# Starting the first half of an output projection inside the attention that feeds it, with a third pair of weight places

### What does this kernel compute?

```python
def second_block(x, norm_g, w_in_a, sinks_a, w_in_b, w_out, final_g):
    B, S, _ = x.shape
    cos, sin = rope_tables(S)
    h = x
    for i in range(DEPTH_2):
        hn = rmsnorm_2(h, norm_g[i])
        j = i // N_MIXERS
        if i % N_MIXERS == 0:
            q, k, v, z = split_proj(hn, w_in_a[j], N_KV_A)
            q, k = apply_rope(q, cos, sin), apply_rope(k, cos, sin)
            o = sliding_window_sink_attention(q, k, v, sinks_a[j])
        else:
            q, k, v, z = split_proj(hn, w_in_b[j], N_KV_B)
            q, k = apply_rope(q, cos, sin), apply_rope(k, cos, sin)
            o = moba_attention(q, k, v)
        o = o.reshape(B, S, MIX_WIDTH) * jax.nn.silu(z)
        h = h + o @ w_out[i]
    return rmsnorm_2(h, final_g)
```

### What was edited?

Two of the four chunks of `o` are begun inside the woven part. When all of z is done, VectorE and ScalarE split the first three loads of `o` and gate blocks 0 to 3, then 4 and 5; TensorE adds k = 0..3 and then 4, 5 of chunk 0, then of chunk 1. The weave's ratio goes from 26:16 to 26:19. After the attention, blocks 6 and 7 are gated, chunks 0 and 1 are finished with k = 6, 7, and chunks 2 and 3 follow whole. A third pair of places (4, over memory that is free by then) is added for `o`, whose four loads use pairs 4, 0, 1, 4. The first two loads of what follows the layer are both split before the residual of the last chunk. Within a group of gates, VectorE gates the next block before it writes the low part of the one before.

```diff
-        self.WH, self.WL = [self.R_(4 * j, 2) for j in range(4)], [self.R_(4 * j + 2, 2) for j in range(4)]
+        self.WH, self.WL = [self.R_(u, 2) for u in (0, 4, 8, 12, 12)], [self.R_(u, 2) for u in (2, 6, 10, 14, 16)]
...
+            over_pairs(0, 1)
             columns("qa%d" % l, src, 0, 256)
...
+            over_pairs(4, 0, 1, 4)
             columns("o%d" % l, A["w_out_2"][l], 0, 1024)
...
+        if q == at["o0"]:
+            return [self.dve.val(("final1", "o", 7))]
...
TensorE:
                 yield from self.t_proj(e, "z" + n, 4, H, ready, DB, lambda c: [(dve, ("scaled", "z" + n, c))])
+                for c in range(2):
+                    for ks in ((0, 1, 2, 3), (4, 5)):
+                        o_part(c, ks)
+                        yield
+            gated = self.halves("gated" + n)
+
+            def o_part(c, ks):
+
+                q = self.at["o" + n] + c
+                if ks[0] == 0:
+                    self.o_free[c] = self.take(DB.next(), ("o" + n, c), *self.by_dve("o" + n)(c))
+                wp, b = both(self.pair_w(q), k_), self.where["o" + n, c]
+                for i in range(2):
+                    for k in ks:
+                        for w in self.Tw.new(*self.o_free[c], dve.val(("lo", q, k // 4)), *gated(k)):
+                            e.wait_ge(*w)
+                        m = self.t_three(e, self.ps[:, b, i * T:(i + 1) * T], both(wp, lambda v: v[:, k, i * P:(i + 1) * P]),
+                                         both(both(self.zp, F), lambda v: v[:, k, :]), k == 0 and i == 0, k == 7)
+                        if i == 1 and k % 4 == 3:
+                            m.then_inc(*self.pe.inc(("used", q, k // 4), *([("ps", "o" + n, c)] if k == 7 else [])))
...
-                  dense_z(), 26, 16)
+                  dense_z(), 26, 19)
             self.end(self.pe, "att" + n)
-            after = "final2" if l else "norm21"
-            run(self.t_proj(e, "o" + n, 4, both(self.zp, F), self.halves("gated" + n), Ring(0, 1, 3, 4), self.by_dve("o" + n),
-                            lambda: self.t_rms(e, after, self.B(9), Ring(2 if l else 7), range(6), last=False)))
+            after, OR = "final2" if l else "norm21", Ring(3, 4)
+            o_part(0, (6, 7))
+            o_part(1, (6, 7))
+            for c in (2, 3):
+                run(self.t_fm(e, "o" + n, c, self.at["o" + n] + c, both(self.zp, F), gated, OR, self.by_dve("o" + n),
+                              (lambda: self.t_rms(e, after, self.B(9), Ring(2 if l else 7), range(6), last=False)) if c == 3 else None))
...
VectorE (ScalarE alike, with a_ahead and a_split):
                 silu_last("z" + n, 3)
+                self.v_ahead(e, self.at["o" + n])
+                for fs in ((0, 1, 2, 3), (4, 5)):
+                    gated(fs)
+                    yield
+                self.v_ahead(e, self.at["o" + n] + 1)
+                yield
+                yield
+
+            def gated(fs):
+                def rest(f):
+                    for w in self.Vw.new(self.act.val(("gated" + n, "h", f))):
+                        e.wait_ge(*w)
+                    e.tensor_tensor(F(self.zp[1])[:, f, :], F(self.qb)[:, f, :], f_(F(self.zp[0])[:, f, :]), ALU.subtract).then_inc(*dve.inc(("gated" + n, "l", f)))
+                for f in fs:
+                    q = F(self.qb)[:, f, :]
+                    for w in self.Vw.new(self.act.val(("att" + n, "o", f)), dve.val(("out", "z" + n, f // 2))):
+                        e.wait_ge(*w)
+                    e.scalar_tensor_tensor(out=q, in0=q, scalar=0.5, in1=F(self.zb)[:, f, :], op0=ALU.mult, op1=ALU.mult).then_inc(*dve.inc(("z", n, f)))
+                    if f > fs[0]:
+                        rest(f - 1)
+                rest(fs[-1])
...
-                  dense_z(), 26, 16)
+                  dense_z(), 26, 19)
             self.end(dve, "att" + n)
-            for f in range(8):
...
+            gated((6, 7))
...
             def chunk(e, name, c):
-                residual(e, name, c)
                 if c:
                     gained(c - 1)
+                if c == 3:
+                    self.v_ahead(e, self.at["ffn00.in"] if l else self.at["qa1"])
+                residual(e, name, c)
             run(self.v_proj(e, "o" + n, 4, chunk))
             self.end(dve, "layer" + n)
             gained(3)
-            second = (self.at["ffn00.in"] + 1) if l else self.at["k1"]
-            self.v_lo(e, second, 0)
-            self.v_lo(e, second, 1)
-            self.v_next = second + 1
```

More of the change, by code:

```diff
@@ L1979, in dense_z @@
                 yield from self.a_proj(e, "z" + n, 4, tanh_z)
+                self.a_ahead(e, self.at["o" + n])
+                for fs in ((0, 1, 2, 3), (4, 5)):
+                    gated(fs)
+                    yield
+                self.a_ahead(e, self.at["o" + n] + 1)
+                yield
+                yield
+            def gated(fs):
+                self.a_split(e, "gated" + n, self.qb, self.zp, lambda f: [dve.val(("z", n, f))], fs)
             weave(self.a_attention(e, "att" + n, 8, l == 0, 2, self.a_pv_pair("att" + n, lambda i: F(self.qb)[:, i, :]), True),
-                  dense_z(), 26, 16)
+                  dense_z(), 26, 19)
             self.end(act, "att" + n)
-            self.a_split(e, "gated" + n, self.qb, self.zp, lambda f: [dve.val(("z", n, f))])
+            gated((6, 7))
             after, hi = ("final2", self.H3[0]) if l else ("norm21", self.H[0])
@@ L1993, in chunk @@
                     gained(c - 1)
+                if c == 3:
+                    self.a_ahead(e, self.at["ffn00.in"] if l else self.at["qa1"])
             run(self.a_proj(e, "o" + n, 4, chunk))
@@ L1996, in a_second @@
             gained(3)
-            second = (self.at["ffn00.in"] + 1) if l else self.at["k1"]
-            self.a_hi(e, second, 0)
             self.a_sqrt_table(e)
-            self.a_hi(e, second, 1)
-            self.a_next = second + 1
         self.end(act, "final2")
@@ L3247, in begin @@
         self.a_next = self.v_next = 0
-        self.bank_free = [()] * 8
+        self.bank_free, self.o_free = [()] * 8, {}
         self.mix_places()
```

### What did one profiled run look like?

The page is one execution under the profiler, slowest core; times in us unless marked ns, Lnnn a source line. Parts: engine busy times, 40 slices in busy tenths (PEclk is TensorE's granted clock), DMA queues, the critical chain, the costliest instruction groups (busy, mean ns, idle before and its releaser), DMA issues.

```text
span 2807.2 us, 37710 instructions
## 1 busy us (share of the span) xinstructions
PE 2352.6 (84%) x16488; PEld 1678.4 (60%) x16488; DVE 1230.8 (44%) x1752; ACT 931.9 (33%) x1521; POOL 61.0 (2%) x36
## 2 busy tenths in 40 slices
PE   8999998656666565656789899999999999988998
PEld 8897784111211121111569778888788888867787
DVE  5567552000000010100376655577655557744654
ACT  5556541000000000000355544345443444633442
POOL 0000010000000000000000000000000000032000
PEclk9999999787877888787899999999999999999999
DMA  7553469999999999999624265565554653402552
GB/s 236 171 157 117 139 218 386 428 428 427 428 428 428 427 428 428 428 428 428 234 91 136 95 206 180 195 225 182 193 180 166 220 198 119 158 33 78 183 192 91
DMA packets 248213, 695.45 MB, mean 248 GB/s; under 512 B 11600, under 2 KB 191056, under 8 KB 221552
## 3 DMA queue, kind: packets, MB, share of 16 engines
q1 hardware_dynamic: 245744, 679.15, 63.8%
q0 software_dynamic: 2016, 13.67, 1.3%
q10 hardware_dynamic: 288, 0.22, 0.0%
HBM read 691.95 MB, written 1.05 MB: 247 GB/s over the span
## 4 chain that ended last, share of the span: by engine, by line
PE 57%; DMA 30%; DVE 8%; ACT 3%; issue 1%; POOL 0%; DVEq 0%; ACTq 0%
PE ps L569 15%; PE ps L571 15%; PE ps L570 15%; DMA af<-in_w_exp_up 13%; DMA af<-in_w_exp_gate 7%; DMA af<-in_w_exp_down 7%; DVE ar L542 2%; PE ps L1630 2%; PE ps L2555 1%; DMA af<-in_w_in_a 1%; PE ps L864 1%; PE ps L1660 1%; ACT af L1044 1%; PE ps L2153 1%; DVE af L1080 1%
## 5 line engine op out<-in xcount | busy, mean ns | idle before, releaser
L569 PE MATMUL ps<-ar 128*128 128x512 f32 (+2 forms) x2648 | 929.9, 351 | 28.4 <-DVE ar L542 8.6
L570 PE MATMUL ps<-ar 128*128 128x512 f32 (+2 forms) x2648 | 911.7, 344 | 0.0
L571 PE MATMUL ps<-ar 128*128 128x512 f32 (+2 forms) x2648 | 911.5, 344 | 0.0
L542 DVE TENSOR_TENSOR ar<-af,ar 128x1024 fp32r<-128x1024 f32 x516 | 604.3, 1222 | 293.5 <-ACT ar L531 293.4
L569 PEld LDWEIGHTS ps<-ar 128*128 128x128 f32 x2648 | 505.6, 191 | 106.5 <-issue 11.6
L531 ACT ACTIVATE ar<-af 128x1024 fp32r<-128x1024 f32 x516 | 511.3, 1048 | 173.5 <-PE ps L571 151.0
L571 PEld LDWEIGHTS ps<-ar 128*128 128x128 f32 x2648 | 505.6, 191 | 59.3
L570 PEld LDWEIGHTS ps<-ar 128*128 128x128 f32 x2648 | 506.2, 191 | 55.8 <-issue 0.2
L1630 PE MATMUL ps<-af 128*32 128x512 f32 x2048 | 333.5, 786 | 227.5 <-DMA af<-in_w_exp_up 124.2
L1630 PEld LDWEIGHTS ps<-af 128*32 128x32 f32 x2048 | 64.7, 128 | 482.0 <-DMA af<-in_w_exp_up 198.8
L1793 DVE TENSOR_TENSOR af<-af,ps 128x512 f32<-128x512 f32 x16 | 11.0, 688 | 542.5 <-ACT af L1698 542.5
(11 more groups left out here) (308 smaller groups left out, 1635.7 us busy)
## 6 DMA issues: line engine op xcount, KB each, us to landing
af<-in_w_exp_gate SPq DMA_DIRECT2D x64, 2048.0 KB, 41.5
af<-in_w_exp_up SPq DMA_DIRECT2D x64, 2048.0 KB, 40.7
af<-in_w_exp_down SPq DMA_DIRECT2D x64, 2048.0 KB, 41.2
af<-in_ffn_w_in SPq DMA_DIRECT2D x88, 1024.0 KB, 5.8
af<-in_ffn_w_out SPq DMA_DIRECT2D x44, 1024.0 KB, 5.2
af<-in_w_in SPq DMA_DIRECT2D x34, 1024.0 KB, 5.3
af<-in_sgu_w_in SPq DMA_DIRECT2D x16, 1024.0 KB, 6.9
af<-in_w_out SPq DMA_DIRECT2D x12, 1024.0 KB, 5.2
```

What stands on the lines that cost most here:

```text
L542: e.tensor_tensor(self.WL[load.pair][:, c], self.base(i)[:, c], f_(self.WH[load.pair][:, c]), ALU.subtract).then_inc(*self.dve.inc(("lo", ...
L569: e.matmul(o, lh, rh, start=start, stop=False, skip_group_check=True)
L570: e.matmul(o, lh, rl, start=False, stop=False, skip_group_check=True)
L571: return e.matmul(o, ll, rh, start=False, stop=stop, skip_group_check=True)
```

### What were the times without the change?

| what | us |
|---|---|
| median of three runs | 2810.97 |
| lowest and highest | 2805.08, 2814.04 |
| the profiled execution | 2809.21, span 2807.2 |
| TensorE matmul busy | 2352.6 (84%) |
| VectorE busy | 1230.8 (44%) |
| ScalarE busy | 931.9 (33%) |
| gates of the attention's output, layer 0 | first at 1470.0 |
| gates of the attention's output, layer 1 | last at 1604.5 |

### What was expected?

TensorE was taken to bound most of the second block's attention, not its end. Net 5 to 6 us a layer plus 1 to 2 us from the earlier split made 13 us off 2811: 2798 us, range 2788 to 2808.

### Faster or slower?

New time over old: 1.0034, so close to no change.

The changed kernel takes 2818.68 us (2816.87 to 2821.71) against 2810.97 us before, each the median of 7 runs; the ratio is 1.0034, 95% interval 1.0024 to 1.0043. It is slower by 7 to 12 us, where 13 us less was forecast. The profiled execution took 2819.82 us, its span 2817.8 us. (Later experiments ran beside the kernel before on chips where that took 2804 to 2806 us, so they are compared by their ratio to it.)

The account below looks back on a forecast made before the run.

Parts of the forecast that it names:

- TensorE bounds the kernel through most of the attention, not at its end.: Second block's attention: TensorE busy for all of 1440 to 1450, but only 5.47 us of 1460 to 1470.
- The attention ends 4 to 6 us later.: End of each layer's attention: gates and load splits added to VectorE there delay it by 4 to 6 us.
- 5 us of gates and the splits: VectorE inside the attention: six blocks to gate, 5 us with low parts, and two more load splits, 2.27 us each.
- The projection behind it is 10 to 11 us shorter.: Output projection after each attention: 10 to 11 us shorter, leaving net 5 to 6 us a layer.
- the hole: Attention's end: TensorE partly idle, some 7 us idle and 5 us of lost clock in a layer, 12 together.
- The third pair gives 1 to 2 us more.: Next stage's second load, at 1631.11: split before the last chunk is done, saving 1 to 2 us more.
- one split of 1.23 us: Split of the next stage's second load, on the chain at 1631.11, in front of a stretch at clock 0.66.
- The way to the other side: Attention: added VectorE work, about 10 us a layer, and TensorE's in-order waits outweigh the gain; about 2818 us, slower 0.06.
- The forecast's 0.25 us for the lower: Attention's end, 1460 to 1480: time the forecast gave one matmul at a clock of 0.51.

### Why was the prediction wrong?

The forecast was 2798 us (2788 to 2808), 13 us less than before; the changed kernel took 2818.68 us against 2810.97.

**The main cause of the measured outcome** is where the new ratio puts instructions in TensorE's order, above all the first gated part of the projection, ahead of the transposes and values of the seventh pair of heads. (The attention is 26 steps; 16 steps of dense work, in the change 19, are woven into them in proportion, the early parts last.) In the changed kernel the early parts put one step later on all three engines, behind those transposes and values, and nothing else altered, took the ratio to the kernel before from 1.0034 to 0.9991: some 12 us, the whole loss (by the traces 13.7 us). The last two of the four early parts then fall behind the attention, where in the change one does, and each projection takes 3.6 us more than in the change; that is in the 13.7. The old ratio alone put back in the changed kernel, which moves the early parts behind the attention, took it to 0.998. The new ratio alone, in the kernel before and with nothing begun early, made that slower by a ratio of 1.0043 (about 11 us). The forecast priced the move from 26:16 to 26:19 at nothing. It does two things.

First, the rotations. At 26:16 the second rotation of q stands behind the transposes and values; at 26:19 it stands ahead of the transposes. Both use banks 4 and 5, so the transposes wait until VectorE has read the rotation, and VectorE makes the next pair's mask and maximum first. TensorE's timeline, the kernel before and then after (start us, us, line):

```profile
1420.46 1.12 PE L1876 MATMUL ps<-af,cst 128*128 128x512 f32 x2
1421.73 0.55 PE L996 MATMUL ps<-cst,af 128*128 128x128 f32 x3
1424.64 0.55 PE L996 MATMUL ps<-cst,af 128*128 128x128 f32 x3 [2.35 <-DVE af L2014]
```

```profile
1419.16 1.13 PE L1880 MATMUL ps<-af,cst 128*128 128x512 f32 x2
1421.13 0.93 PE L1153 MATMUL ps<-af 64*128 64x128 f32 x8 [0.85 <-DVE af L1110]
1421.99 1.12 PE L1880 MATMUL ps<-af,cst 128*128 128x512 f32 x2
1430.65 1.54 PE L1000 MATMUL ps<-cst,af 128*128 128x128 f32 x6 [7.53 <-DVE af L2049]
```

VectorE's side of it in the kernel after, what stands ahead of the read at 1429.91:

```profile
1427.60 0.95 DVE L1110 SCALAR_TENSOR_TENSOR af<-cst,ps 128x768 f32<-128x768 f32 x1
1428.58 1.01 DVE L1123 TENSOR_REDUCE sm<-af 128x2 f32<-128x256 f32 x2
...
1429.91 0.68 DVE L2049 TENSOR_TENSOR af<-ps,af 128x512 f32<-128x512 f32 x1
```

A wait of 7.53 us in place of 2.35, and the 24 matmuls behind it took 5.08 us (1431.84 to 1436.92) where they took 3.11.

Second, the first gated part stands ahead of the seventh pair's transposes. TensorE's timeline and the chain that ended last, after:

```profile
1465.99 0.93 PE L1153 MATMUL ps<-af 64*128 64x128 f32 x8
1476.03 0.55 PE L573 MATMUL ps<-ar 128*128 128x256 f32 x1 [9.12 <-DVE ar L2142]
...
1481.05 0.82 PE L1000 MATMUL ps<-cst,af 128*128 128x128 f32 x6
...
1472.37 2.27 DVE ar L546 x2
1474.64 0.35 DVE af L2147
1475.01 0.43 ACT ar L923
1475.46 0.44 DVE ar L2142
...
1481.57 0.87 ACT af L1036 x2
1482.45 1.74 ACT af L1048 x8
1484.72 1.01 DVE af L1084 x4
...
1486.55 0.43 DVE ar L2142
```

The scores of the last pair are out at 1466.9. The next instruction wants a gated block, which VectorE has only at 1475.9, behind the low parts of two weight loads. VectorE was busy for 8.75 us of the 9.0 from 1466.9 to 1475.9, and for 9.82 of the 10 us of 1600 to 1610, where TensorE waits for layer 1's first gated block (7.6 us): the order makes TensorE wait, and VectorE's queue sets how long. The transposes of the seventh pair, whose input VectorE had normalized at 1466, start at 1481.05; ScalarE's copies, its exponentials of the last pair, VectorE's normalization and the gates of blocks 4 and 5 follow one by one, and TensorE waits a second time, 3.75 us. The Trainium skill, PSUM — Partial Sum Buffer, section Engine vs sequencer instructions, says that matmuls start and complete in program order, even where weights are loaded ahead. This trace agrees: what was ready 15 us earlier did not pass the waiting product.

The two overlap, and what they cost does not add up. With only the rotations at their old places the ratio was 1.002, with the gated part moved behind the seventh pair's transposes, but still ahead of its values, 1.0025: 4.5 and 4.9 us by the traces, and 13.2 with both (0.9993). With only the rotations put back, the waits for gated blocks stayed at 23.5 us; TensorE arrived at them sooner. With the gated part behind the values too, its move alone brought 13.7 us, though the waits for the rotations stayed at 10.8; the old places of the rotations on top of it brought nothing clear (ratio 0.9999 for 0.9991, intervals that overlap; 0.9 us by the traces). So moving the gated part alone removes the loss of the changed kernel. Why the waits for the rotations cost so little there was not settled, nor which part of the ratio's 11 us in the kernel before is theirs and which comes from z running out early.

**"TensorE bounds the kernel through most of the attention, not at its end."** Right: in the kernel before it is busy for all of 1440 to 1450 and for 5.47 us of 1460 to 1470. The step from there to a gain failed.

**"The attention ends 4 to 6 us later."** This is the step of the prediction that failed: its stretch grew by 25.6 us in layer 0 and by 21.7 in layer 1. The estimate counted the work added to VectorE, 5 us of gates and the splits. It did not ask which instruction stands ahead of which in TensorE's queue, and what that does to the chain of softmax steps.

**"The projection behind it is 10 to 11 us shorter."** Right in kind, too small: 14.0 and 13.8 us.

**Could the early start have paid?** In none of the six orders tried. One step later, the second block's attentions and projections took 247.0 us against 241.3 in the kernel before; with the old places of the first seven dense steps as well 246.0, and with these alone 247.6, although in the last two the rotation waits were those of the kernel before, 4.0 us. Beside the kernel with the ratio alone (253.4 us) the early start does pay 6.4 us: it fills a part of the hole that the new ratio makes. With the first seven steps as before, TensorE stood still for 11.0 us in one piece in layer 0, waiting for the first gated block: in VectorE's queue the maximum of the last pair, z's last product, a wait of 2.7 us for ScalarE's exponentials, the normalization, one weight split of 2.35 us and the gate stand ahead of its low part. The attention output of blocks 0 to 3 was there long before, but their gates stand in the queues of VectorE and ScalarE among the softmax steps of the last pairs, the chain that makes the hole. This reading of the remaining 5 to 6 us rests on the traces; no run took VectorE's work away.

**"The third pair gives 1 to 2 us more."** A third pair of weight places lets the next stage's second load be split before the last chunk is done. Mis-sized: these two alone, on the kernel before, gave a ratio of 0.9968, some 8 us, and the last stretch, to the feed-forward's first transposes, fell from 33.0 to 25.8 us. In the kernel before TensorE had stood in front of the feed-forward's second load for 4.64 us,

```profile
1632.47 0.77 PE L569 MATMUL ps<-ar 128*128 128x512 f32 x1 [4.64 <-DVE ar L542]
```

and then taken 5.30 us at the lower clock for 12 matmuls of 512 columns that take 2.75 us with the splits moved: 7.2 us in all. The forecast counted one split of 1.23 us and not the wait it stood in, nor the clock behind it. The third pair and the earlier splits were not run apart.

**The way to the other side** was named with about 2818 us, against 2818.68 measured: added work on VectorE, and TensorE, waiting in order for a gated block, holds up the transposes behind it. The mechanism is what the runs show; it got a chance of 0.06 (slower by over 0.3%) and no share of the sum. The match of the number is in part luck: by the traces it is 19.5 us more in attentions and projections less the 7.2 us of the end. How much is VectorE's load by itself was not measured; 5 to 6 us stay in the best orders.

The account by the traces: 13.7 us for the gated part's place, 5.8 for the rest of the change even with it one step later, less 7.2 for the earlier splits, makes the 12.3 of the changed kernel.

### What carries over to other kernels?

When a static order is interleaved from two streams, a new ratio moves every step of the stretched one, not only the ones added; list for the engine that bounds the stage which instruction now stands ahead of which, and for each what it waits for. Work put into a hole should not need the engines whose queues make the hole. Judge a change that bundles several moves by each alone: here the early splits by themselves made the kernel faster by 0.3%, and the rest of the change hid it.

### What did the runs show of the hardware?

A wait of TensorE cost more than its length. Behind the waits of 7.53 and 9.12 us of the kernel after the granted clock was at the lower level, 1.2 GHz (0.50 in 1432 to 1436, 0.54 in 1476 to 1481), and 24 matmuls of 256 columns took 5.1 and 5.2 us in place of 3.1: 2 us more each time. Behind the wait of 4.64 us of the kernel before (0.52 in 1632.5 to 1637.7) 12 matmuls of 512 columns took 5.30 us in place of 2.75. Behind one of 3.25 us in layer 1 (0.50 in 1567 to 1572) 24 of 256 columns took 5.4 us. The kernel before has a fall at the first of these spots, in layer 0, behind a wait of 2.35 us: its eight value products at 1425.76 took 1.53 us where others take 0.87, and its rotation at 1427.22 2.08 us for 1.12. But the clock was back at 1430.72, when z's 24 matmuls began and took 3.11 us. So what a fall costs depends on what work lies behind it.

The matmuls of 256 columns, each with new weights, start every 0.21 us at the lower level and every 0.12 us at the higher. (The forecast's 0.25 us for the lower was the busy time of a stretch over its count, and is too long.) The Trainium skill, TensorE: Matmul & The Clock Gate, section Wait — 56ns, not 53.3ns?, gives the columns divided by the clock, plus about 2.5 ns at the higher level; by that an estimate of 213 and 109 ns. The trace agrees at the lower level; at the higher it shows a tenth more, and the measurement decides.
